# A two-layer decoder step on one core: the rows of layer 0 are normed and transposed inside the first projection instead of in a block of their own

## The diff under test

The block `first_stage` and its barrier are gone. For layer 0, `project_in` loads the rows of x itself into three slots, squares them on ScalarE, scales them on VectorE, transposes them on TensorE into banks 6 and 7 and multiplies by the gain on VectorE, straight into the tile `h` from which the high and low parts are made; `h_next` is not used in layer 0. The look-ups come first on TensorE, then the transposes of tiles 0 and 1; those of tile t+2 follow the matmuls of tile t of chunk 0. The spreads to `wdist` are issued during chunk 2 and the page table's loads during chunks 4 to 7; the page table's arithmetic stands at the end of the block. The zero fills are issued during chunks 0 and 1. The prompt rows are no longer copied into `x_cur`: the output projection of layer 0 reads them from the input. Chunk 0 of layer 0 uses six PSUM banks instead of eight. Tiles that live only at the start of the block share addresses with weight and output tiles used later. Layer 1 goes on as before.

```diff
-FIRST_COPIES = 16 * 5
+FIRST_COPIES = 16 * 4
...
-        first_stage(kit, env, io, tabs)
-        kit.next_stage()
...
-def first_stage(kit, env, io, tabs):
-
-
-    nc, S, ps, ident, mhalf = kit.nc, kit.sem, env["ps"], env["ident"], env["mhalf"]
-    x_cur, y_mix, z = env["x_cur"], env["y_mix"], env["z"]
-    V = nc.vector
-    with ExitStack() as c:
...
-                st(x_cur[rows(NT), :], N.xt[:, NT])
-                sp.wait_ge(S("zeroed"), 1)
-                st(y_mix[TOK:ROWS, :], zrow[0:ROWS - TOK, :])
-                for c in range(0, DIN, 1024):
-                    n = min(1024, DIN - c)
-                    st(z[0:PADROWS, c:c + n], zrow[0:PADROWS, 0:n])
-                norm_stored(kit, sp)
-                st.all_in()
...
-                for t in range(TT):
-                    norm_turn(kit, env, N, pe, t)
-                    if t < 8:
-                        for j in range(4 * t, 4 * t + 4):
-                            a = SL + (j // 16) * 2048 + j % 16
-                            nc.tensor.matmul(ps[:, 4, j * H:j * H + H], oned[:, a:a + 16 * 127 + 1:16], rel[:], start=True, stop=True)
...
-                act.wait_ge(S("row_stored"), 16)
-                norm_stored(kit, act)
-                for h in range(H):
-                    act.dma_start(env["wdist"][h], env["wrow"][h].partition_broadcast(P)).then_inc(env["first_copies"], 16)
-                act.dma_start(x_cur[0:SEQ, :], io["x_prompt"][0]).then_inc(env["first_copies"], 16)
...
+class FirstRows:
+
+
+    def __init__(self, nc, ctx, conv, turned, high, low, out):
...
+        self.x = conv("fr_x", [P, 3, D])
+        self.xn = turned("fr_xn", [P, 2, D])
+        self.seen = (high("fr_seen0", [33, 2048]), low("fr_seen1", [33, 2048]))
+        self.rest = out("fr_rest", [33, NDEC - PAST])
+        self.oneh = out("fr_oneh", [33, TWC], skip=3 * ZC * 4)
+        self.rows = self.oneh[0:H]
+        self.gT = sb("fr_g", [P, KD])
+        self.ss = sb("fr_ss", [P, 3, TT])
+        self.rel = sb("fr_rel", [33, H])
+        self.zrow = sb("fr_zrow", [P, DIN // 5])
+        self.ptab = sb("fr_ptab", [P, 2 * NB], I32)
+        self.part = sb("fr_part", [P, 1], I32)
+        self.low3 = sb("fr_low3", [P, 1], I32)
...
+    def bank(n):
+
+        return n % 6 if FIRST and n < TT else n % NBK
+
+    before = {n: max([m for m in range(n) if bank(m) == bank(n)], default=None) for n in range(NZ * TT)}
...
+                def load_x(t):
+                    if t >= 3:
+                        sp.wait_ge(S("x_normed"), t - 2)
+                    if t < NT:
+                        sp.dma_start(F.x[:, t % 3], io["x_prompt"][0, t * P:t * P + P, :]).then_inc(S(f"x_in{t % 3}"), 16)
+                    else:
+                        sp.wait_ge(S("x_padded"), 1)
+                        sp.dma_start(F.x[0:NB, t % 3], io["x_sample"][:, 0, :]).then_inc(S(f"x_in{t % 3}"), 16)
+
+                if FIRST:
+                    load_x(0)
+                    ld = Loads(sp, S("ld"))
+                    ld(F.rel[0:32, :], io["rel_bias"])
+                    ld(F.oneh[:], io["c_onehot"])
+                    sp.dma_start(ident[:], io["c_ident"]).then_inc(S("ident_in"), 16)
+                    for T in range(2):
+                        ld(F.seen[T][:], io["c_onehot_dec"][:, 2048 * T:2048 * T + 2048])
+                    ld(F.rest[:], io["c_onehot_dec"][:, PAST:NDEC])
+                    load_x(1)
+                    first_weights()
+                    norm_gain(kit, io, F, sp, 0)
+                    load_x(2)
+                    fills = Loads(sp, S("filled"))
+                    tables = Loads(sp, S("table_in"))
+                else:
+                    load_h(0)
+                    first_weights()
+                    load_h(1)
+                    load_h(2)
+
+                def beside(n):
+
+                    if n == 0:
+                        sp.wait_ge(S("rows_ready"), 1)
+                        sp.dma_start(env["wrow"], F.rows).then_inc(S("row_stored"), 16)
+                        sp.wait_ge(S("zeroed"), 1)
+                    if n == 6:
+                        sp.wait_ge(S(f"x_in{NT % 3}"), 16 * 3)
+                        fills(x_cur[rows(NT), :], F.x[:, NT % 3])
+                    if n < 5:
+                        a = DIN // 5 * n
+                        fills(z[0:PADROWS, a:a + DIN // 5], F.zrow[0:PADROWS, :])
+                    if n in (8, 9):
+                        a = 512 * (n - 8)
+                        fills(y_mix[TOK:ROWS, a:a + 512], F.zrow[0:ROWS - TOK, 0:512])
+                    if n in (18, 20, 22, 24):
+                        hh = (n - 18) // 2
+                        if hh == 0:
+                            sp.wait_ge(S("row_stored"), 16)
+                        sp.dma_start(env["wdist"][hh], env["wrow"][hh].partition_broadcast(P)).then_inc(env["first_copies"], 16)
+                    if 36 <= n < 68 and n % 2 == 0:
+                        g = (n - 36) // 2
+                        tables(F.ptab[8 * g:8 * g + 8, :], io["page_table"].rearrange("b (t g) -> g (b t)", g=16)[g]
+                               .partition_broadcast(8), slow=True)
 
                 def conv_consts():
+                    if FIRST:
+                        sp.wait_ge(S("x_normed"), TT)
+                        sp.wait_ge(S("filled"), 16 * 8)
...
+                def look_up():
+                    pe.wait_ge(S("rel_ready"), 1)
+                    pe.wait_ge(S("ld"), 16 * 5)
+                    for a in range(4):
+                        m = nc.tensor.matmul(ps[0:H, a, 0:TWC // 4], F.rel[:], F.oneh[:, a * (TWC // 4):(a + 1) * (TWC // 4)], start=True, stop=True)
+                    m.then_inc(S("looked_up"), 1)
+                    for j in range(32):
+                        nc.tensor.matmul(ps[:, 4, j * H:j * H + H], F.seen[j // 16][:, j % 16:j % 16 + 16 * 127 + 1:16], F.rel[:], start=True, stop=True)
+                    for j in range(4):
+                        a = SWN - PAST + j
+                        nc.tensor.matmul(ps[:, 4, 128 + j * H:128 + j * H + H], F.rest[:, a:a + 4 * 127 + 1:4], F.rel[:], start=True, stop=True)
+                    nc.tensor.matmul(ps[0:1, 4, 160:160 + H], F.rest[:, SNW - PAST:SNW - PAST + 1], F.rel[:], start=True, stop=True)
+                    nc.tensor.matmul(ps[0:H, 5, 0:256], F.rel[:], F.rest[:, 0:256],
+                                     start=True, stop=True).then_inc(S("sample_looked_up"), 1)
+
+                def turn(t):
+                    pe.wait_ge(S("x_normed"), t + 1)
+                    if t:
+                        pe.wait_ge(S("h_ready"), t)
+                    for k in range(KD):
+                        m = nc.tensor.transpose(ps[:, 6 + k // 4, (k % 4) * P:(k % 4) * P + P], F.xn[:, t % 2, k * P:k * P + P], ident[:])
+                    m.then_inc(S("x_turned"), 1)
+
+                if FIRST:
+                    look_up()
+                    pe.wait_ge(S("ident_in"), 16)
+                    turn(0)
+                    turn(1)
+                    pe.wait_ge(S("rows_ready"), 1)
...
+                        if FIRST and i == 0 and t + 2 < TT:
+                            turn(t + 2)
...
+                    G_.iota(F.part[:], [[0, 1]], base=0, channel_multiplier=1).then_inc(S("numbered"), 1)
+                    pool.wait_ge(S("zeroed"), 1)
+                    for t in range(TT):
+                        pool.wait_ge(S("x_eps"), t + 1)
+                        G_.tensor_tensor(F.stat(2, t), F.stat(1, t), mhalf[:, 0:1], ALU.pow).then_inc(S("x_rms"), 1)
+                        if t == 5:
+                            pool.wait_ge(S("x_normed"), 6)
+                            G_.memset(F.x[:, NT % 3], 0.0).then_inc(S("x_padded"), 1)
...
+                def square(t):
+                    act.wait_ge(S(f"x_in{t % 3}"), 16 * (t // 3 + 1))
+                    if t >= 2:
+                        act.wait_ge(S("x_turned"), t - 1)
+                    A.activation(F.xn[:, t % 2], F.x[:, t % 3], ACT.Square, scale=1.0 / 32.0, accum_out=F.stat(0, t)).then_inc(S("x_squared"), 1)
...
+                    square(0)
+                    square(1)
+                    for k in range(4):
+                        high(0, k)
+                    h_high(0)
+                    for k in range(4, KD):
+                        high(0, k)
+                    square(2)
+                    act.wait_ge(S("sample_looked_up"), 1)
+                    for t in range(TT):
+                        if t + 1 < TT:
+                            h_high(t + 1)
+                        if t < KD:
+                            high(1, t)
+                        if t + 3 < TT:
+                            square(t + 3)
+                        chunk(0, t)
...
+                def eps(t):
+                    dve.wait_ge(S("x_squared"), t + 1)
+                    V.tensor_scalar(F.stat(1, t), F.stat(0, t), EPS, None, ALU.add).then_inc(S("x_eps"), 1)
+
+                def scale(t):
```

(184 more changed lines are left out.)

131 lines of the change are left out of this document (16 added, 115 removed).

## The computation

```python
def _rmsnorm(x, g):
    y = x32 * lax.rsqrt(jnp.mean(x32 * x32, axis=-1, keepdims=True) + EPS)
    return (y * g.astype(jnp.float32)).astype(x.dtype)
...
def _layer(x, pos0, l, st, prm):
    h = _rmsnorm(x, prm['norm_pre_mix'][l])      # x: (1, 1024, 1024) and (8, 1, 1024)
    z = h @ prm['w_in'][l]                       # 1024 -> 3740 columns
    ...                                          # retention, mLSTM, gated delta, NSA on the parts of z
    x = x + _rmsnorm(y @ prm['w_out'][l], prm['norm_post_mix'][l])
    ...                                          # ConvFFN, once more added to x
def _t5_bias(rel_bias, dist):                    # rel_bias: (32, 4), looked up by bucket of distance
    ...
    return rel_bias[bucket].astype(jnp.float32)
```

## Baseline

| what | value |
|---|---|
| median of three runs | 4122.63 us |
| span of the profiled execution | 4111.3 us |
| TensorE (PE) busy over the span | 3677.8 us, 89% |
| VectorE (DVE) busy | 1908.6 us, 46% |
| ScalarE (ACT) busy | 1260.1 us, 31% |
| first matmul of the whole program | at 13.10 us |
| matmul busy time, 431 to 436, 446 to 451 and 451 to 456 us | 5.00, 1.11 and 0.00 us |

### Its profile

The page is one execution under the profiler, slowest core; times in us unless marked ns, Lnnn a source line. Parts: engine busy times, 40 slices in busy tenths (PEclk is TensorE's granted clock), DMA queues, the critical chain, the costliest instruction groups (busy, mean ns, idle before and its releaser), DMA issues. The chain is left out here.

```text
span 4111.3 us, 55178 instructions
## 1 busy us (share of the span) xinstructions
PE 3677.8 (89%) x22004; PEld 3151.8 (77%) x22004; DVE 1908.6 (46%) x3752; ACT 1260.1 (31%) x2863; POOL 411.4 (10%) x287
## 2 busy tenths in 40 slices
PE   5999697698979999999979996967798999999998
PEld 3888587446668999997768885854465799999875
DVE  3234487663444333335541336875533543333345
ACT  2111265452222212124331113645422321121333
POOL 0035101002100000000000550010021100000000
PEclk9999799798989999999989997978898999999999
DMA  7344332306332222255542433332252422222653
GB/s 241 130 145 148 100 110 83 103 7 221 161 123 90 65 75 64 76 189 192 199 156 92 165 129 110 99 96 58 90 213 94 152 64 78 62 78 62 231 180 134
DMA packets 304475, 499.98 MB, mean 122 GB/s; under 512 B 66757, under 2 KB 228325, under 8 KB 299632
## 3 DMA queue, kind: packets, MB, share of 16 engines
q1 hardware_dynamic: 298955, 421.21, 32.1%
q0 software_dynamic: 4608, 67.11, 4.0%
q10 hardware_dynamic: 656, 8.13, 0.6%
HBM read 395.16 MB, written 116.52 MB: 124 GB/s over the span
## 5 line engine op out<-in xcount | busy, mean ns | idle before, releaser
L1042 PE MATMUL ps<-h_hi,fu_hi 128*128 128x344 f32 x2112 | 682.3, 323 | 10.1 <-DVE h_lo L1266 7.3
L1044 PE MATMUL ps<-h_hi,fu_lo 128*128 128x344 f32 x2112 | 677.5, 321 | 0.0
L1043 PE MATMUL ps<-h_lo,fu_hi 128*128 128x344 f32 x2112 | 677.1, 321 | 0.0
L565 PE MATMUL ps<-zi_whi,h_hi 128*128 128x468 f32 (+1 forms) x1152 | 433.4, 376 | 49.6 <-DVE zi_wlo L646 49.6
L1042 PEld LDWEIGHTS ps<-h_hi,fu_hi 128*128 128x128 f32 x2112 | 398.1, 188 | 14.1 <-DVE h_lo L1266 7.8
L1044 PEld LDWEIGHTS ps<-h_hi,fu_lo 128*128 128x128 f32 x2112 | 398.8, 189 | 0.0
L1043 PEld LDWEIGHTS ps<-h_lo,fu_hi 128*128 128x128 f32 x2112 | 398.2, 189 | 0.0
L569 PE MATMUL ps<-zi_wlo,h_hi 128*128 128x468 f32 (+1 forms) x1024 | 384.5, 375 | 0.0
L570 PE MATMUL ps<-zi_whi,h_lo 128*128 128x468 f32 (+1 forms) x1024 | 384.1, 375 | 0.0
L1068 PE MATMUL ps<-fd_whi,fd_fhi 128*128 128x512 f32 x704 | 276.6, 393 | 15.0 <-DVE fd_flo L1283 14.2
L565 PEld LDWEIGHTS ps<-zi_whi,h_hi 128*128 128x128 f32 x1152 | 217.6, 189 | 79.2 <-DVE h_lo L642 50.8
(11 more groups left out here) (624 smaller groups left out, 6736.4 us busy)
## 6 DMA issues: line engine op xcount, KB each, us to landing
w_ahead<-w_ffn_down SPq DMA_DIRECT2D x44, 1024.0 KB, 5.5
z<-zi_z SPq DMA_DIRECT2D x112, 234.0 KB
zi_h<-z SPq DMA_DIRECT2D x64, 384.0 KB, 4.6
f_all<-fu_f SPq DMA_DIRECT2D x44, 516.0 KB, 3.3
w_ahead<-w_ffn_gate SPq DMA_DIRECT2D x44, 512.0 KB, 4.8
w_ahead<-w_ffn_up SPq DMA_DIRECT2D x44, 512.0 KB, 6.1
fd_raw<-w_ffn_down SPq DMA_DIRECT2D x22, 1024.0 KB, 5.7
zi_raw<-w_in SPq DMA_DIRECT2D x24, 936.0 KB, 5.5
```

What stands on the lines that cost most here:

```text
L565: nc.tensor.matmul(out, rows_hi, w_hi[:, i % 2, k, c0], start=(k == 0), stop=False)
L1042: nc.tensor.matmul(out, up_hi[f % 2][:, j, k, :], h_hi[:, k, seg], start=(k == 0), stop=False)
L1043: nc.tensor.matmul(out, up_hi[f % 2][:, j, k, :], h_lo[:, k, seg], start=False, stop=False)
L1044: m = nc.tensor.matmul(out, up_lo[f % 2][:, j, k, :], h_hi[:, k, seg], start=False, stop=(k == KD - 1))
```

## Forecast, written ahead of the run

It took only block order to bound the kernel at the start, TensorE idling before the projection: 48.5 - 13.3 - 3 + 1.5 = 33.7 us less; 33 us off 4122.6 gave 4089.5 us, range 4079 to 4102.

## On the chip

The edit saved 1.1% of the run time.

The kernel after takes 4079.38 us (median of four, 4073.56 to 4088.77) against 4122.99 us (four, 4120.8 to 4128.51). The ratio is 0.9891 with a 95% interval of 0.9871 to 0.9911: about 45 us less (37 to 53), where 33 were forecast. Timed once more beside other runs of the kernel before, the ratio was 0.9872 (0.9838 to 0.9906).

The account below looks back on a forecast made before the run.

Parts of the forecast that it names:

- where the time is and that it counts fully: Before the projection: TensorE idle from about 55 to 92.05 us; whatever starts the projection earlier counts fully.
- the price of the transposes between the products: Chunk 0: seven transposed tiles now stand between the products, 7 x 1.9 = 13.3 us given back.
- the start of the projection: First product of the projection at about 43.5 us after the change, 48.5 us earlier.
- the chain of gain, high part and low part: After the eight transposes, before the first product: gain 1.22, high part 1.06, low part about 1.22 us.
- a gap of 3 us after tile 0: Chunk 0: VectorE has weights, gain, sample tables and a scaling to do before the next transposes; 3 us lost.
- 1.5 us saved by a busy engine ahead of the first products: First products, before at half pace (0.39 us apart): a busy TensorE ahead of them saves about 1.5 us.
- The range: Whole kernel: forecast time between 4079 and 4102 us, around 4089.5 us.
- The other side: Whole kernel slower: shared SyncE queue might lose more than 50 us, for 4140 us; chance of slower 0.02.
- The fear that shared queues would hold every tile of chunk 0: Loads of x, weights, fills and spreads share SyncE's queue in order, holding each tile by 5 us or so.

## Looking back

### Why the prediction was right in direction and too small

**What made the kernel faster.** TensorE stood idle for 37 us, from 55 to 92 us, ahead of the first product of the projection. The change takes that wait away and wins 46.7 us by the end of the projection; timed, the kernel is about 45 us faster. With only the four spreads moved and the prompt rows no longer copied, and the separate block kept, 22.5 us were won there and the kernel took 4103.0 us against 4129.1. With the block gone and those transfers back at the front, 29.7 us were won and it took 4102.1 us. So a little under half of the gain is 8 MB of transfers that no longer stand ahead of the first loads, and the rest comes with the end of the separate block. That block held a store and reload of the normed rows, the zero fills, a barrier, and seven of the nine transposed tiles that now come behind the first product. What each of these gives was not tested one by one. A part of the rest is the new order of the first loads: with the old order 3.0 us less were won.

**Right: where the time is and that it counts fully.** The prediction took the stretch in front of the projection for the whole of the effect, since TensorE is busy for 100.00 of 100 us once it runs. After the change it still is, with the spreads beside it at a DMA share of 0.44, and all 46.7 us won at chunk 1 are there at the end of the projection.

**Wrong: the price of the transposes between the products.** It charged 7 x 1.9 = 13.3 us, from the 1.97 us that eight of them took in the old block. This is the step that failed most: between the products eight take 1.03 us, and a tile with them takes 5.98 to 6.00 us where one without took 5.10. That is about 0.9 us a group and 6.2 us for seven. Issuing the seven groups twice bears it out: that cost about 6 us more. The old row was one of TensorE at half its pace. In the kernel with the transfers back at the front, eight transposes right after an idle stretch took 1.97 us at a granted clock of 0.50 (1.2 GHz) and later 1.04 us at 0.99 to 1.00 (2.4 GHz). The Trainium skill, page "TensorE: Matmul & The Clock Gate", section "What's actually happening", has the slow state as the default, which activity releases. By that rule and these rows the trace agrees. I read the granted clock of 1.00 in the old block's rows as full pace, while the products' own distance, 0.39 us and then 0.21 for 468 columns, says otherwise. The clock records of the trace of before begin only at 96.4 us, where the distance changes, and the windows ahead of them show 1.00.

**Wrong: the start of the projection.** It was put at 43.5 us and came at 39.66. The sum took the look-ups' start of 13.10 us from the old trace, although the diff puts the rows of tile 1 and the gain behind their tables; they began at 9.64. With the old order put back they began at 11.77 and the first product came 2.1 us later. The look-ups were 0.6 us shorter than worked out, and the chain of gain, high part and low part fitted to 0.2 us.

**Wrong: a gap of 3 us after tile 0.** None occurred. VectorE was through with the scaling at 45.29 us and TensorE came to the next transposes at 46.13. The slack is small, 0.84 us, and it hangs on the half pace of the first seven products, which cost about 1.3 us: at full pace from the start TensorE would have come some 0.4 us before VectorE was through (an estimate from the distances of 0.39 and 0.21 us). So it is in part luck that there was no gap at all.

**Wrong: 1.5 us saved by a busy engine ahead of the first products.** They still began 0.39 us apart. Seven were that slow instead of eleven, which is about 0.7 us; in a second profile of the same kernel there were fourteen, and nothing was saved. Dense products put ahead of the look-ups did not bring full pace to the projection either.

The misses are 3.8 + 7.1 + 3.0 - 0.8 = 13.1 us, and the distance from the forecast 33.7 to the 46.7 us at the end of the projection is 13.0. The range ended at 4079 us, a gain of 43.6. The median of 4079.38 us stands at that very edge, and by the ratio, 44.9 us, the gain lies beyond it. The range was too narrow on the fast side, since the three large terms, the start, the transposes and the gap, had been taken at their dear end.

**The other side.** The fear that shared queues would hold every tile of chunk 0 did not come true: TensorE was busy for all of the 40.90 us from tile 1's transposes to 87 us. It was no empty fear. With the spreads and the copy of the prompt rows at the front, ScalarE waited 15.4 us for one load of x and TensorE stood for 10.9 us.

### What to carry to other kernels

A block that only prepares the first stage's input costs what TensorE waits ahead of that stage, and a good part of it may be bulk transfers issued at the block's end: look first at what is queued ahead of the next stage's first load, as moving or dropping those alone gave about half of the gain here. When an instruction is moved to a place where its engine works at another clock, price it from a row at that clock; check the clock by the spacing of products of known width, not by one column. Put bulk transfers beside a stage whose next inputs are already there. Beside chunk 0, which needed a new tile every 6 us, 8 MB cost 17 us here; beside chunk 2 the 4 MB that were left cost nothing that can be seen.

### What the runs showed of the hardware

- The granted clock stands at 1.00 in the windows up to 91 us of the kernel before and up to 42 us of the changed one, where the products' spacing doubles its pace only at 96.4 and 42.5 us. With dense products put ahead, the same look-ups that take 14.03 us under "1.00" take 14.02 us under 0.50. The traces' clock records begin at 96.4 and 42.5 us, and the column could not be trusted ahead of them.
- Small one-hot look-ups, nearly all with 128-column weights and 4 moving columns, kept TensorE shown busy for 100% of 16.5 us, at a granted clock of 0.50 (1.2 GHz) throughout. Busy time in the profile did not mean full pace.
- Two profiles of the same program had their first products at half pace until 42.5 and 45.2 us: 1.1 us of difference from that alone.
- Timed runs of one and the same kernel, the one before, went from 4110.28 us at a mean granted clock of 0.946 to 4138.02 us at 0.939.
